# A place of its own for the squares of the row norm, and threshold searches in half rows behind VectorE's other tasks

## The diff under test

Squares now go into `squares`, 2048 columns of `Wh[1]`, a weight buffer that this stage leaves unused. The wait for PE's transposes moves from ACT's square to DVE's scaling, and each square waits for the one before it. The load of weights into `Wh[1]` moves from behind the sign matrices of tile 4 to behind those of tile 7 and the last square.

The search of tiles with more than 12 key blocks (3, 4, 5 and the opening of 6) goes in two halves of a row for maximum, minimum, count and mask, with one more add or max on a single column to join them. The steps of a search are spread over a block by a cost instead of by number, and at each operation DVE's tasks now stand ahead of the search's steps, where they stood behind them. Only the semaphore counts change elsewhere.

```diff
@@ -255,9 +255,6 @@
     gK_b = kbias_b[:, 0:256].bitcast(F32)
     gk_in = wsem("p_key_gain_in")
     Wpq = [Wh[4][:, :, 256 * i:256 * i + 256] for i in range(2)]
-    NB = 5 + 2 + 3 * NBIS + 1
-    NS = NBIS + 3
-
     hres = [X2[i // 2][:, :, :, :].rearrange("p j c t -> p (j c t)").bitcast(F32)[:, (i % 2) * D:(i % 2 + 1) * D] for i in range(4)]
 
     def load_x(qt):
@@ -273,36 +270,68 @@
 
         wload(Wpq[p % 2], w_in, C_AQ + p * 256, 256, p_qw[p])
 
-    def dve_bisect(i, s, bis, n0):
-
-        a, z, w, nk = acc[i % 2], bst[i % 2], bhw[i % 2], 128 * NKB[i]
-        if s == 0:
-            dve.tensor_reduce(out=z[:, 1:2], in_=a[:, 0:nk], axis=AX.X, op=ALU.max).then_inc(bis, 1)
-            dve.tensor_reduce(out=z[:, 0:1], in_=a[:, 0:nk], axis=AX.X, op=ALU.min).then_inc(bis, 1)
-        elif s == 1:
-            d0 = nk - 128
-            dve.wait_ge(bis, n0 + 2)
+    def search_steps(i):
+
+        parts = 2 if NKB[i] > 12 else 1
+        l = [(k, 0, q, parts) for k in ("max", "min") for q in range(parts)] + [("init", 0, 0, 1)]
+        l += [("count", it, q, parts) for it in range(NBIS) for q in range(parts)]
+        return l + [("mask", 0, q, parts) for q in range(parts)]
+
+    def search_incs(k, q, parts):
+
+        last = q == parts - 1
+        return {"max": 1 + (last and parts > 1), "min": 1 + (last and parts > 1), "init": 5,
+                "count": 1 + (last and parts > 1) + 2 * last, "mask": 1}[k]
+
+    STEPS_OF = [search_steps(i) for i in range(8)]
+    AT_OF = [[sum(search_incs(k, q, p) for k, _, q, p in l[:n]) for n in range(len(l) + 1)] for l in STEPS_OF]
+    BIS0 = [sum(a[-1] for a in AT_OF[:i]) for i in range(9)]
+
+    def dve_bisect(i, s, bis):
+
+        a, z, w = acc[i % 2], bst[i % 2], bhw[i % 2]
+        kind, it, q, parts = STEPS_OF[i][s]
+        n0, wd = BIS0[i] + AT_OF[i][s], 128 * NKB[i] // parts
+        seg, part, last = slice(q * wd, (q + 1) * wd), 6 + q, q == parts - 1
+        if kind in ("max", "min"):
+            c, op = (1, ALU.max) if kind == "max" else (0, ALU.min)
+            col = part if parts > 1 else c
+            if parts > 1 and q == 0:
+                dve.wait_ge(bis, n0)
+            dve.tensor_reduce(out=z[:, col:col + 1], in_=a[:, seg], axis=AX.X, op=op).then_inc(bis, 1)
+            if parts > 1 and last:
+                dve.wait_ge(bis, n0 + 1)
+                dve.tensor_tensor(out=z[:, c:c + 1], in0=z[:, 6:7], in1=z[:, 7:8], op=op).then_inc(bis, 1)
+        elif kind == "init":
+            d0 = 128 * NKB[i] - 128
+            dve.wait_ge(bis, n0)
             dve.tensor_tensor(out=a[:, 0:384], in0=a[:, 0:384], in1=kbias_b[:, :], op=ALU.add).then_inc(bis, 1)
             dve.tensor_tensor(out=a[:, d0:d0 + 128], in0=a[:, d0:d0 + 128], in1=tri_neg[:, :], op=ALU.add).then_inc(bis, 1)
             dve.tensor_tensor(out=z[:, 5:6], in0=z[:, 1:2], in1=z[:, 0:1], op=ALU.subtract).then_inc(bis, 1)
-            dve.wait_ge(bis, n0 + 5)
+            dve.wait_ge(bis, n0 + 3)
             dve.tensor_scalar(out=w[:, :], in0=cpow[:, :], scalar1=z[:, 5:6], scalar2=None, op0=ALU.mult).then_inc(bis, 1)
-            dve.wait_ge(bis, n0 + 6)
+            dve.wait_ge(bis, n0 + 4)
             dve.tensor_tensor(out=z[:, 2:3], in0=z[:, 0:1], in1=w[:, 1:2], op=ALU.add).then_inc(bis, 1)
-        elif s < 2 + NBIS:
-            it = s - 2
-            c0 = n0 + 7 + 3 * it
-            dve.wait_ge(bis, c0)
-            dve.tensor_scalar(out=mk[i % 2][:, 0:nk], in0=a[:, 0:nk], scalar1=z[:, 2:3], scalar2=None, op0=ALU.is_ge, op1=ALU.add,
-                              accum_out=z[:, 3:4]).then_inc(bis, 1)
-            dve.wait_ge(bis, c0 + 1)
-            dve.tensor_scalar(out=z[:, 4:5], in0=z[:, 3:4], scalar1=255.5, scalar2=0.5, op0=ALU.is_ge, op1=ALU.subtract).then_inc(bis, 1)
-            dve.wait_ge(bis, c0 + 2)
-            dve.scalar_tensor_tensor(out=z[:, 2:3], in0=z[:, 4:5], scalar=w[:, it + 1:it + 2], in1=z[:, 2:3], op0=ALU.mult,
-                                     op1=ALU.add).then_inc(bis, 1)
+        elif kind == "count":
+            col = part if parts > 1 else 3
+            if q == 0:
+                dve.wait_ge(bis, n0)
+            dve.tensor_scalar(out=mk[i % 2][:, seg], in0=a[:, seg], scalar1=z[:, 2:3], scalar2=None, op0=ALU.is_ge, op1=ALU.add,
+                              accum_out=z[:, col:col + 1]).then_inc(bis, 1)
+            if last:
+                n1 = n0 + 1
+                if parts > 1:
+                    dve.wait_ge(bis, n1)
+                    dve.tensor_tensor(out=z[:, 3:4], in0=z[:, 6:7], in1=z[:, 7:8], op=ALU.add).then_inc(bis, 1)
+                    n1 += 1
+                dve.wait_ge(bis, n1)
+                dve.tensor_scalar(out=z[:, 4:5], in0=z[:, 3:4], scalar1=255.5, scalar2=0.5, op0=ALU.is_ge, op1=ALU.subtract).then_inc(bis, 1)
+                dve.wait_ge(bis, n1 + 1)
+                dve.scalar_tensor_tensor(out=z[:, 2:3], in0=z[:, 4:5], scalar=w[:, it + 1:it + 2], in1=z[:, 2:3], op0=ALU.mult,
+                                         op1=ALU.add).then_inc(bis, 1)
         else:
-            dve.wait_ge(bis, n0 + NB - 1)
-            dve.tensor_scalar(out=mk[i % 2][:, 0:nk], in0=a[:, 0:nk], scalar1=w[:, NBIS + 1:NBIS + 2], scalar2=z[:, 2:3],
+            dve.wait_ge(bis, n0)
+            dve.tensor_scalar(out=mk[i % 2][:, seg], in0=a[:, seg], scalar1=w[:, NBIS + 1:NBIS + 2], scalar2=z[:, 2:3],
                               op0=ALU.add, op1=ALU.is_ge).then_inc(bis, 1)
 
     L6 = [(6, "count", it, q) for it in range(NBIS) for q in range(4)] + [(6, "mask", 0, q) for q in range(4)]
@@ -376,6 +405,7 @@
         xst = [sb(f"xst{i}", [128, D], F32, es)[:, :] for i in range(2)]
         maskT = sb("maskT", [128, 84, 128], BF16, es)
         xr = sb("xr", [128, 4, KC, 128], BF16, es)
+        squares = Wh[1][:, 0:4, :].rearrange("p c n -> p (c n)")
         R = [sb(f"R{i}", [128, 1024], BF16, es) for i in range(4)]
         Ds = [sb(f"Dsgn{i}", [128, 16, 128], BF16, es) for i in range(2)]
         nss, nrs = ([sb(f"{n}{i}", [128, 1], F32, es) for i in range(2)] for n in ("nss", "nrs"))
@@ -460,7 +490,8 @@
                 for h in range(16):
                     pool.tensor_scalar(out=Ds[i % 2][:, h, :], in0=ident[:, :], scalar1=sgnw[:, i, h:h + 1], scalar2=None,
                                        op0=ALU.mult).then_inc(ds_pool, 1)
-                if i == 4:
+                if i == 7:
+                    pool.wait_ge(nsq, NT)
                     wload(Wh[1][:, :, :], w_in, C_HI, 512, h_w[1])
             pool.wait_ge(pj_pe, PPOS["I", 7, 7] + 1)
             wload(Wh[0][:, :, :], w_in, C_HF, 512, h_w[0])
@@ -514,7 +545,7 @@
                     c = g * 8 + q
                     m = pe.transpose(out=TP[:, q * 128:(q + 1) * 128], in_=xn[j % 2][:, c * 128:(c + 1) * 128], identity=ident[:, :])
             elif kind == "M":
-                pe.wait_ge(bis, NB * (j + 1))
+                pe.wait_ge(bis, BIS0[j + 1])
                 q0, cnt = mask_groups(j)[g]
                 for q in range(cnt):
                     m = pe.transpose(out=TP[:, q * 128:(q + 1) * 128], in_=mk[j % 2][:, (q0 + q) * 128:(q0 + q + 1) * 128], identity=ident[:, :])
@@ -595,9 +626,10 @@
         def act_norm(s):
             act.wait_ge(x_in[xslot(s)], 16 if s < 4 else 16 * (s // 2))
             if s >= 2:
-                act.wait_ge(tp_pe, TPOS["T", s - 2, 1] + 1)
                 act.wait_ge(nrt, 2 * (s - 1))
-            act.activation(out=xn[s % 2], in_=xst[xslot(s)], func=AF.Square, scale=float(D ** -0.5),
+            if s >= 1:
+                act.wait_ge(nsq, s)
+            act.activation(out=squares, in_=xst[xslot(s)], func=AF.Square, scale=float(D ** -0.5),
                            accum_out=nss[s % 2][:, 0:1]).then_inc(nsq, 1)
             act.wait_ge(nsq, s + 1)
             if s >= 2:
@@ -619,7 +651,7 @@
             i, c0, wd = units[k]
             act.wait_ge(sum_pe, k + 1)
             if c0 == 0 and i >= 2:
-                act.wait_ge(bis, NB * (i - 1))
+                act.wait_ge(bis, BIS0[i - 1])
             act.copy(out=acc[i % 2][:, c0:c0 + wd], in_=SM[:, 0:wd]).then_inc(acc_act, 1)
 
         def run_act():
@@ -644,6 +676,8 @@
 
         def dve_scale(s):
             dve.wait_ge(nrt, 2 * s + 2)
+            if s >= 2:
+                dve.wait_ge(tp_pe, TPOS["T", s - 2, 1] + 1)
             dve.scalar_tensor_tensor(out=xn[s % 2], in0=xst[xslot(s)], scalar=nrs[s % 2][:, 0:1], in1=gain_b,
                                      op0=ALU.mult, op1=ALU.mult).then_inc(nst, 1)
 
@@ -696,22 +730,25 @@
                 if b == 0:
                     for k in at[0]:
                         dve_task(k)
-                s, cnt = 0, len(ops(b))
+                s, spent, cnt = 0, 0, len(ops(b))
+                steps = STEPS_OF[b - 2] if b >= 2 else []
+                if b == 8:
+                    steps = [x for x in steps if x[0] in ("max", "min", "init")]
```

(12 more changed lines are left out.)

## The computation

```python
def rms_norm(x, gain):
    xf = x.astype(jnp.float32)
    y = xf * lax.rsqrt(jnp.mean(xf * xf, axis=-1, keepdims=True) + EPS)
    return (y * gain.astype(jnp.float32)).astype(x.dtype)
...
        logits = jnp.einsum('bthd,bsd->bths', qib, k_idx)       # 16 heads of 64
        idx_score = jnp.einsum('bth,bths->bts', wb, jax.nn.relu(logits))
        visible = s_pos[None, :] <= t_pos[:, None]
        idx_score = jnp.where(visible[None], idx_score, -jnp.inf)
        _, sel = lax.top_k(idx_score, top)                       # top = 256 of up to 4096
...
h = h + hybrid_mixer(rms_norm(h, norm_mix[l]), w_in[l], ...)     # h: (2, 4096, 2048)
h = h + memory_cross_attention(rms_norm(h, norm_cross[l]), rms_norm(mem, mem_norm[l]), ...)
h = h + sqrelu_mlp(rms_norm(h, norm_mlp[l]), w_up[l], w_down[l])
```

## Where the time went without the edit

| what | value |
|---|---|
| time, median of 3 runs | 3150.35 us |
| the profiled execution: its own time, its span | 3150.59 us, 3149.0 us |
| spans of the 8 cores | 3127.1 to 3149.0 us |
| busy over the span: PE, DVE, ACT, POOL | 89%, 49%, 42%, 11% |
| ReLU of the logits (L640), ACT, 320 of them | 308.2 us |
| counts of the search (L296), DVE, 84 of them | 174.1 us |
| squares of the norm (L600), ACT, 30 of them | 57.3 us |
| scaling of the rows (L647), DVE, 30 of them | 70.8 us |

### One profiled run, no edit

One profiled execution on the slowest core, in us unless ns is written; L12 is line 12 of the kernel. 1 busy time (PEld: TensorE's weight loads), 2 busy tenths in 40 slices (PEclk: granted clock), 3 DMA queues, 4 the chain that ended last, 5 costly groups with the idle time before them and its releaser, 6 DMA issues.

```text
span 3149.0 us, 54042 instructions; the slowest of 8 cores (3127.1 to 3149.0 us)
## 1 busy us (share of the span) xinstructions
PE 2808.7 (89%) x17917; PEld 1496.3 (48%) x18232; DVE 1557.0 (49%) x2805; ACT 1311.5 (42%) x2943; POOL 334.2 (11%) x347
## 2 busy tenths in 40 slices
PE   3667777899998999799999999898799999999999
PEld 3444433345554555456565656444444444444444
DVE  3567788447756776334233333326424435243445
ACT  2456777944444444446465555216421111211110
POOL 2211111012222222100000000000000100001000
PEclk8898999999999999899999999999999999999999
DMA  8435221382148213376435442682454453635443
GB/s 178 140 98 120 81 72 50 88 160 67 58 111 138 70 58 85 110 159 130 133 113 135 126 138 98 197 142 41 64 78 74 70 92 54 106 56 84 78 71 117
DMA packets 181690, 317.78 MB, mean 101 GB/s; under 512 B 25520, under 2 KB 126768, under 8 KB 174000
## 3 DMA queue, kind: packets, MB, share of 16 engines
q0 software_dynamic: 119776, 117.87, 26.2%
q1 hardware_dynamic: 61648, 196.43, 18.7%
HBM read 395.98 MB, written 36.18 MB: 137 GB/s over the span
## 4 chain that ended last, share of the span: by engine, by line
PE 69%; ACT 10%; DVE 9%; issue 6%; DMA 5%; ACTq 0%; DVEq 0%; SPq 0%; POOL 0%; POOLq 0%
PE ps L222 45%; PE ps L1339 13%; PE fr_lg L564 3%; ACT R L640 2%; PE fr_sm L576 2%; DVE A L1098 2%; DVE Wh L296 2%; PE ps L1403 2%; PE ps L1390 2%; DVE X L647 1%; DMA X<-w_in 1%; DMA Wh<-w_in 1%; DMA X<-xnTs 1%; ACT X L600 1%; ACT lf L974 1%
## 5 line engine op out<-in xcount | busy, mean ns | idle before, releaser
L222 PE MATMUL ps<-Wh,Wh 128*128 128x512 bf16 x3510 | 776.6, 380 | 8.3 <-ACT Wh L1941 1.8
L222 PEld LDWEIGHTS ps<-Wh,Wh 128*128 128x128 bf16 x3584 | 351.0, 98 | 428.3 <-issue 10.4
L1339 PE MATMUL ps<-Wh,X 128*128 128x512 bf16 x1929 | 460.4, 381 | 33.7 <-DVE knp L1505 21.4
L2144 DVE TENSOR_TENSOR X<-ps,X 128x512 f32<-128x512 f32 x256 | 176.8, 692 | 474.5 <-PE ps L222 439.3
L222 PE MATMUL ps<-Wh,X 128*128 128x512 bf16 (+1 forms) x1760 | 353.9, 352 | 16.2 <-DMA Wh<-w_in 7.0
L1981 ACT ACTIVATE hx<-ps 128x512 f32<-128x512 f32 x128 | 76.4, 597 | 691.1 <-PE ps L222 691.1
L640 ACT ACTIVATE R<-fr_lg,absw 128x1024 bf16<-128x1024 f32 (+1 forms) x320 | 308.2, 1031 | 52.8 <-PE fr_lg L564 46.6
L222 PE MATMUL ps<-X,Wh 128*128 128x128 bf16 (+1 forms) x2048 | 291.0, 299 | 17.6 <-ACT kk L955 17.6
L1550 DVE TENSOR_TENSOR ptm<-ptb,maskT 128x512 bf16<-128x512 bf16 x288 | 122.3, 426 | 343.4 <-ACT ptb L1477 338.2
L1339 PEld LDWEIGHTS ps<-Wh,X 128*128 128x128 bf16 x2016 | 187.6, 98 | 219.1 <-issue 37.8
L222 PEld LDWEIGHTS ps<-Wh,X 128*128 128x128 bf16 x1824 | 176.3, 99 | 164.2 <-issue 18.7
(11 more groups left out here) (229 smaller groups left out, 3066.1 us busy)
## 6 DMA issues: line engine op xcount, KB each, us to landing
X<-xnTs SPq DMA_DIRECT2D x48, 2048.0 KB, 9.4
Wh<-w_down POOLq DMA_DIRECT2D x64, 512.0 KB, 11.2
xst<-xs SPq DMA_DIRECT2D x30, 1024.0 KB, 6.0
Wh<-w_in POOLq DMA_DIRECT2D x8, 2048.0 KB, 25.3
xnTs<-xr SPq DMA_DIRECT2D x32, 512.0 KB, 6.9
Wh<-w_up POOLq DMA_DIRECT2D x8, 2048.0 KB, 24.8
Wu<-w_up POOLq DMA_DIRECT2D x8, 2048.0 KB, 24.9
Wh<-w_in POOLq DMA_DIRECT2D x12, 1024.0 KB, 18.9
```

What stands on the lines that cost most here:

```text
L222: i = pe.matmul(ps, lhs(c), rhs(c), start=(c == 0), stop=(c == n - 1))
L1339: m = pe.matmul(bank(G)[:, :], x[:, G % 4, c, :], w[:, c, :], start=(c == 0), stop=(c == KC - 1))
L2144: dve.tensor_tensor(out=hres[qt][:, n * 512:(n + 1) * 512], in0=ps[3 + d % 3][:, :], in1=hres[qt][:, n * 512:(n + 1) * 512], op=ALU.add).t ...
```

## On the chip

New time over old: 0.9929, so faster.

The changed kernel takes 3132.23 us (median of 6 runs) against 3150.07 us; the ratio is 0.9929, with a 95% interval of 0.9907 to 0.9952. Some executions of every kernel here take up to 14% longer, with a lower granted clock on one die (3352.58 and 3464.89 us of these six); the ratios leave them out and compare each kernel with the kernel before, run beside it.

The account below looks back on a forecast made before the run. The prediction held that engines waiting for each other, with none full, set the first 650 of 3149 us. Gains of 32 + 8 = 40 us, less about 3 us, gave 3113 us, range 3080 to 3143.

Parts of the forecast that it names:

- The early term: About 100 to 320 us, every engine a third free: fewer waits between engines win 15% of 220 us, 32 us.
- The late term: 320 to 575 us, searches of tiles 3 to 5: halves add 17 us on DVE, at most 15 us winnable, 8 taken.
- ACT set the pace from 575 us on: First stage from 575 us: ACT's ReLUs set the pace, so nothing changes there.
- the moved load as harmless: The weight load moved behind the last square is wanted only near 650 us; no cost was entered.
- the three us it took off for the start of the next stage: Start of the stage after the first: about 3 us subtracted from the 40 us gain.
- The way to the other side: Slower end, 3170 us: DVE limits late blocks, its 17 us count fully, early waits change names, load lands late; slower 0.03.

## Review

### Why the prediction was right in its direction and range, and where its sum was off

The prediction said 3113 us, with 3080 to 3143 us as the range and a forecast of 85% for a move within 2%. Measured were 3132.23 us against 3150.07 us, ratio 0.9929 (0.9907 to 0.9952). Direction and range hold; the gain of 37 us that it forecast was 18 to 22 us.

**The main cause of the gain is the wait that ACT no longer has ahead of its square.** In the kernel before, the squares went into the buffer that PE's transposes still read, and ACT stood 63.0 us for PE between 60 and 545 us, with the ReLU of the next logits behind that wait. With the squares apart and nothing else changed the kernel took 3134.3 us (ratio 0.9934); with the same buffer and the same later weight load, but the wait kept in ACT, it took 3153.8 us (1.0015), and ACT stood 68.6 us for it. At the end of the first stage, 14.1 of the 19.9 us come with the squares alone. The prediction named this mechanism.

**The second cause is the order of DVE's tasks.** The search part without the separate squares took 3146.5 us (0.9982, with 0.9965 to 0.9998 as the interval), a small gain. On top of the squares the order seems worth more: the changed kernel with the search steps put back ahead of the tasks had a ratio of 0.9956 against 0.9929, with intervals that overlap, and its first stage ended 10.2 us later in the trace. With the steps ahead, DVE waited 10.0 us for ACT's last copy of the sums at the start of searches, and PE 51.4 us for DVE's copies ahead of transposes, where in the changed kernel these are nothing and 37.3 us. The prediction had said that copies come sooner with the tasks ahead; that holds against the same kernel with steps ahead. Against the kernel before, PE's wait for these copies only changed its place: 49.9 us ahead of transposes and 6.0 ahead of projections became 37.3 and 18.0.

**The early term was mis-sized.** The prediction took 15% of the 220 us from about 100 to 320 us, which is 33 us and was entered as 32, because every engine had a third of its time free there. From the end of tile 0 to the end of tile 3 the 8 cores took 195.3 us before and 175.7 us after: 19.6 us, or 10%; with the start of the stage it is 22.5 us. The share had no row under it. That idle time was not all ACT's wait: in the changed kernel ACT waited 65.7 us for logits instead of 41.7 and 61.9 us for projections instead of 46.3; with the squares alone apart it was 54.6 and 89.7 us. A wait of 63.0 us, taken away by itself, ended the stage 14.1 us earlier and moved the time by 16 to 21 us (medians, ratio): a quarter to a third of it.

**The late term was wrong in sign.** The prediction took 8 us of gain from 320 to 575 us, after costing the halves at 17 us of DVE time. The cost was about right: in the blocks of tiles 4 to 6 DVE was busy 223.20 us in halves and 210.92 us in whole rows, 12.3 us more, and it stood 7.0 us longer idle between the search's operations, 19 us in all. (The prediction's own pieces, 42 adds of 154 ns with 0.12 us of gap and 42 fixed parts of a count of "as much again", make 18 us if that means 154 ns and 23 us if it means both, not 17; it left out the halves of maximum, minimum and mask.) But the gain that was to outweigh it was not there: these blocks went from 261.2 to 263.1 us. With the squares alone they took 259.4 us, and with whole rows and all else as changed 256.9 us, so what the rest wins there is 4.3 us, and the halves cost 6.2 us. The whole kernel took 3120.1 us with whole rows (0.9891), 12 us less than with halves. That small operations are enough for this is shown by whole rows with a count over one column (209 ns) and an add over one column (160 ns) added for each iteration: 3138.4 us (0.9947), and 268.6 us for these blocks. That is even 5.5 us more than the halves took, so the placing of the halves' steps may have given a little back; it is not shown.

**The stage's end and what lies behind it.** The prediction let ACT set the pace from 575 us on and took the moved load as harmless. The block of tile 7 took 69.9 us before and 70.6 us after, and PE's one wait for weights in the next stage went from 7.0 to 4.5 us (first the kernel before, then the changed one):

```profile
PE ps L222 <- DMA Wh<-w_in: 7.0, 1, 7.0
...
PE ps L222 <- DMA Wh<-w_in: 4.5, 1, 4.5
```

Both steps hold. Of the three us it took off for the start of the next stage nothing is seen; the stage's sums ended 19.9 us earlier and the kernel was 18 to 22 us faster.

**The way to the other side did not happen.** It was put at 3170 us, with DVE's 17 us coming through in full, the early waits merely changing their names and the moved load landing late. The waits did change their names in part, as said; the load was not late. DVE's added time came through in part, 6.2 us in the blocks of tiles 4 to 6, which fits a DVE that was not yet full there (210.92 of 259.1 us with whole rows). The Trainium skill's page "VectorE: DVE Perf Modes", in the section "The TRN2 errata — SBUF-src ops pay a fixed extra latency per instruction", has each small tile pay the latency between instructions anew. The trace agrees: 2548 ns for two counts over 1024 columns, 2338 ns for one over 2048.

What stays open: the changed kernel differs from the one with the squares alone also in how steps are spread over a block, and this was not run by itself. Whether squares and search part help each other is open too: the two ratios, 0.9934 and 0.9982, make 0.9916 if multiplied (measured 0.9929), while at the stage's end 14.1 and 3.1 us make 17.2 (measured 19.9); neither difference is clear of the noise.

### What to carry to other kernels

An output that nobody reads should not go into a buffer that somebody reads, since the wait it brings on its engine delays all that stands behind it in order. The idle time of a wait says little by itself of what its removal gives, and one has to look at what the engine would wait for next: here a quarter to a third of it came through. Cutting a long step in two so that other tasks get in sooner costs its fixed parts each time, here on the engine that was already the fullest in those blocks; tasks ahead of whole steps gave the gain without that price (3120.1 us).

### What the runs showed of the hardware

A count over one column takes DVE 209 ns and an add of two columns 160 ns, and the add, which waits for the count before it, leaves about 0.11 us idle (4.7 us for 42). So a join that computes next to nothing takes 0.27 us, as much as some 260 columns of the count: going from 1024 to 2048 columns takes 2338 - 1274 = 1064 ns, or 1.04 ns a column.
